# Eight experts' weights staged through DRAM instead of eleven, and an earlier logits copy, in a two-layer mixer and mixture-of-experts trunk

**Trace summary.** The page is one execution under the profiler, slowest core; times in us unless marked ns, Lnnn a source line. Parts: engine busy times, 40 slices in busy tenths (PEclk is TensorE's granted clock), DMA queues, the critical chain, the costliest instruction groups (busy, mean ns, idle before and its releaser), DMA issues.

```text
span 1800.4 us, 29426 instructions; the slowest of 8 cores (1754.6 to 1800.4 us)
## 1 busy us (share of the span) xinstructions
PE 1331.0 (74%) x9500; PEld 959.1 (53%) x9500; DVE 819.9 (46%) x1971; ACT 583.4 (32%) x916; POOL 709.7 (39%) x793
## 2 busy tenths in 40 slices
PE   2699999888825778797627897998894376789920
PEld 2577777666524445455326675776663244556610
DVE  2546574345552222243535655565645222333337
ACT  1444443333311222132114443345331122223325
POOL 1463425333434333344215443454452333345423
PEclk9798999888857978798859997899885588899965
DMA  9999999999758999789566999999997799899674
GB/s 184 144 135 135 136 136 121 134 152 143 126 93 161 262 280 264 193 155 217 102 194 82 117 135 140 140 125 151 153 152 145 122 245 282 229 275 227 115 229 202
DMA packets 72631, 302.97 MB, mean 168 GB/s; under 512 B 17815, under 2 KB 19343, under 8 KB 50176
## 3 DMA queue, kind: packets, MB, share of 16 engines
q0 software_dynamic: 39168, 164.11, 63.8%
q1 hardware_dynamic: 33024, 136.32, 25.6%
q10 hardware_dynamic: 256, 0.20, 0.0%
HBM read 353.72 MB, written 154.04 MB: 282 GB/s over the span
## 4 chain that ended last, share of the span: by engine, by line
PE 34%; DMA 26%; DVE 15%; issue 10%; POOL 5%; another core or an unknown queue 4%; ACT 3%; SPq 1%; DVEq 1%; POOLq 0%; ACTq 0%
DMA arena<-x1b,tcol 15%; PE ps L758 5%; PE ps L540 4%; PE ps L713 4%; PE ps L716 4%; DVE arena L1057 4%; PE ps L611 3%; DMA x1b<-arena 3%; DMA x1d<-arena 3%; PE ps L587 2%; DVE rsc L1060 2%; DMA arena<-x1d 2%; PE ps L490 2%; PE ps L492 2%
## 5 line engine op out<-in xcount | busy, mean ns | idle before, releaser
L1830 POOL DMA_INDIRECT x1d<-arena,tcol x96 | 153.2, 1596 | 366.2 <-ACT arena L1001 243.7
L540 PE MATMUL ps<-arena 128*128 128x256 bf16 (+1 forms) x2108 | 237.3, 274 | 0.2 <-issue 0.2
L540 PEld LDWEIGHTS ps<-arena 128*128 128x128 bf16 x2108 | 202.8, 99 | 28.6 <-issue 0.3
L713 PE MATMUL ps<-arena 128*128 128x384 bf16 (+1 forms) x1024 | 168.0, 309 | 21.5 <-DVE arena L1060 12.4
L1587 POOL TENSOR_TENSOR lnr<-lnmv,mhalf 128x1 f32<-128x1 f32 x66 | 82.4, 1248 | 239.7 <-DVE lnmv L1053 209.7
L716 PE MATMUL ps<-arena 128*128 128x384 bf16 (+1 forms) x1024 | 166.6, 307 | 9.3 <-issue 9.3
L1060 DVE TENSOR_TENSOR arena<-arena,ps 128x384 bf16<-128x384 f32 x128 | 70.6, 554 | 218.3 <-PE ps L716 218.3
L990 ACT ACTIVATE arena<-ps 128x384 f32<-128x384 f32 x128 | 62.7, 490 | 236.0 <-PE ps L713 236.0
L713 PEld LDWEIGHTS ps<-arena 128*128 128x128 bf16 x1024 | 101.7, 101 | 69.5 <-issue 28.1
L587 PE MATMUL ps<-arena 128*128 128x512 bf16 x528 | 127.4, 398 | 14.3 <-DVE arena L1057 14.3
L758 PE MATMUL ps<-arena 128*128 128x512 bf16 x512 | 135.9, 426 | 2.2 <-DVE arena L1060 2.2
(11 more groups left out here) (185 smaller groups left out, 2196.4 us busy)
## 6 DMA issues: line engine op xcount, KB each, us to landing
arena<-wst SPq DMA_DIRECT2D x66, 1024.0 KB, 24.2
wst<-w_gate POOLq DMA_DIRECT2D x22, 1024.0 KB, 50.1
wst<-w_up POOLq DMA_DIRECT2D x22, 1024.0 KB, 53.8
wst<-w_down POOLq DMA_DIRECT2D x22, 1024.0 KB, 51.9
x1d<-arena SPq DMA_DIRECT2D x33, 512.0 KB, 32.0
arena<-x1d SPq DMA_DIRECT2D x33, 512.0 KB, 10.7
arena<-w_gate POOLq DMA_DIRECT2D x10, 1024.0 KB, 20.0
arena<-w_up POOLq DMA_DIRECT2D x10, 1024.0 KB, 23.8
```

Of the source, the lines that this page charges most:

```text
L540: ins = pe.matmul(ps[:, bank, q * 256:q * 256 + n], M.Dk[cc][:, k, :], M.hb[b % 2][:, cc, k:k + n], start=k == 0, stop=k == CW - 1)
L713: ins = pe.matmul(ps[:, pg, 0:n], Wg[:, k, fc * 128:(fc + 1) * 128], xg[:, k, 0:n], start=k == 0, stop=k == 7)
L1830: pool.indirect_dma_start(out=x1d, out_offset=bass.IndirectOffsetOnAxis(ap=tcol[:, q:q + 1], axis=0), in_=yo_b[n % NYO], in_offset=None, b ...
```

**Starting point.**

| | before |
|---|---|
| median of 3 runs | 1808.25 us (1807.72 to 1841.66) |
| the profiled execution | 1802.06 us; span of its slowest core (core 1) 1800.4 us |
| spans of the 8 cores | 1754.6 to 1800.4 us, mean granted clock 0.833 to 0.847 |
| busy share: PE, DVE, POOL, ACT | 74%, 46%, 39%, 32% |
| queue q0 (GpSimd's) | 164.11 MB, 63.8% of 16 engines' span |
| queue q1 (SyncE's) | 136.32 MB, 25.6% of 16 engines' span |
| chain of waits that ended last, by engine | PE 34%, DMA 26%, DVE 15%, issue 10%, POOL 5% |
| largest step of that chain | the gather's DMA, `arena<-x1b,tcol`, 15% |
| PE idle ahead of the transposes of gathered rows (line 701) | 90.5 us, 39 times, ended by the gather's DMA |

**Computes.**

```python
for l in range(2):
    mix = hybrid_mixer(x, ...)             # x@w_in (1024->2048), gMLP gating + causal conv, @w_out
    x = layer_norm(ALPHA * x + mix, ln1_g[l], ln1_b[l])
    ffn = grouped_moe(x, ...)
    x = layer_norm(ALPHA * x + ffn, ln2_g[l], ln2_b[l])

def grouped_moe(x, w_router, router_bias, w_gate, w_up, w_down):
    scores = softmax(x @ w_router)         # 16 experts in 4 groups; best group, then top-2 in it
    combine = renormalised gates of the two chosen experts
    h = silu(x @ w_gate[e]) * (x @ w_up[e])        # 1024 -> 512, for each expert e
    return sum over e of combine[:, e] * (h @ w_down[e])
```

**Modification.** Per layer, experts 4, 5, 7, 8, 10, 11, 13 and 14 stay staged (24 units, not 33). The nine units of experts 6, 9 and 12 are loaded directly, one per turn, in turns 1 to 9, as the three of expert 15 already were in turns 10 to 12. The blocks of the mixer issue 3 or 4 DRAM casts each, in seven blocks, not eight. The two direct units that were loaded right after the last slot scatter are loaded after the first two gathers. The copy of the last block's first tile of logits moves on VectorE from the end of that step to between two parts of the last routing.

```diff
-STAGED = tuple(range(4, 15))
+STAGED = (4, 5, 7, 8, 10, 11, 13, 14)
+
+WALK = {1: 18, 2: 19, 3: 20, 4: 27, 5: 28, 6: 29, 7: 36, 8: 37, 9: 38, 10: 45, 11: 46, 12: 47}
...
-CONVERTED = (4, 4, 4, 5, 4, 4, 4, 4)
+CONVERTED = (3, 3, 4, 4, 4, 3, 3)
@@ VectorE, mixer
                         if GROUPS[g][-1] + 2 == i and i > LAST:
                             route_b(l, g)
+                            if i == LAST + 1:
+                                logits_out(l, LAST, 0)
                             route_c(l, g)
...
-                    if full(l, i - 1) and BLOCKS[i - 1][1] > 1:
+                    if full(l, i - 1) and BLOCKS[i - 1][1] > 1 and i <= LAST:
                         logits_out(l, i - 1, 0)
@@ GpSimd, mixer
                 slot_scatter(l, LAST)
-                for u in ((7, 8), (6, 7))[l]:
-                    load_unit(l, u)
@@ GpSimd, experts
                 gather(l, 0)
                 gather(l, 1)
-                for u in ((9, 10, 11), (8, 9, 11))[l]:
+                for u in ((7, 8, 9, 10, 11), (6, 7, 8, 9, 11))[l]:
                     load_unit(l, u)
                 for e in range(NE):
                     if e + 2 < NE:
                         gather(l, e + 2)
...
-                    if e in (10, 11, 12):
-                        load_unit(l, 35 + e)
+                    if e in WALK:
+                        load_unit(l, WALK[e])
                     scatter_add(l, e)
```

**Estimate beforehand.** The prediction took the expert stage's first half as bound by DMA and the mixer as not much so. 1808 + 40 lost in expert stages - 35 gained = 1813 us, called 1812; 8 in 10 between 1766 and 1852.

**Effect.** Slower: a run takes 0.84% more time than it did.

Measured in alternating runs, the changed kernel takes 1829.31 us (median) against 1813.26 us for the kernel before: ratio 1.0084, 95% interval 1.0063 to 1.0105. That is a small loss, about 15 us, clear of the noise.

The account below looks back on a forecast made before the run.

Parts of the forecast that it names:

- within 2%: Whole kernel: time changes by under 2% either way, chance 0.60; faster by over 2% 0.19, slower by over 2% 0.21.
- The expert stage is bound by DMA, and the casts add DMA time there.: Expert stage: first half at DMA share 0.92 over 206 us, TensorE waiting for gathers; nine units add 29 us DMA time per layer.
- The price of a unit.: Expert stage: 6.75 us per direct unit against 3.5 us of all engines per staged MB, so 3.25 us more each.
- The stage hides 16 us in its first half and up to 30 in its second, so that of 43 us only 20 show.: Expert stage: free DMA time hides part of the added 43 us; 20 us longer per layer, 40 in all.
- The two moved units cost 13.5 us of DMA time per layer.: Expert stage: two direct units moved out of the routing's end add 13.5 us DMA time there.
- The mixer is not bound by DMA, much: Mixers: TensorE 93.28 us busy of 100 at share 1.00 in layer 0; gains of 5 us there, 20 in layer 1.
- The end of the routing, 5 us per layer.: Routing end: slot load without two unit loads beside it, and earlier logits copy, save 5 us each, 10 in all.
- The strongest way to the other side: Mixers give 45 us, routing 10, expert stages grow 5 each as walked units fit the gathers' two-turn lead: 1763 us.
- The rival that the casts hurt by standing ahead of gathers in one in-order queue: Expert stage, raised for the experiments: place matters, so plain copies on GpSimd's queue give ratio 1.000 to 1.008; no chance given.

**Why the prediction was right: two large terms cancel, both larger than forecast.**

The main cause of the measured outcome: 18 weight units loaded with a cast in the two expert stages, where the DMA engines already hold up the gathers, cost more than the mixers gain by 18 conversions fewer. With these casts added and all conversions still made the kernel took 1.0278 times the kernel before (about +51 us; +44 without the longest of its three executions). With the fewer conversions and no casts, the nine units of a layer being copied from other converted ones, it took 0.9778 times (about -41 us). Two further units per layer, moved behind the first gathers, cost 1.0058 alone (about +11 us). The earlier logits copy saves 4 us per layer by the trace (the last router matmuls waited 5.38 us for it, then 1.13), about -8 us. Sum: 51 - 41 + 11 - 8 = +13 us; measured +0.84%, 15 us. The intervals of the first two parts are some 16 and 8 us to either side, so the sum is no sharper than that, and its closeness is in part luck. The logits copy was not run alone: with it and the two units put back, the ratio was 1.0041 against 1.0084, so the two together cost about 0.4% (8 us, and hardly known better than to 8 us), where this sum has 3 us. A second pair confirms the price of the casts: the changed kernel with the same units copied and not cast took 0.9834 times the kernel before, so the casts are worth 2.5%.

The forecast was 1812 us, 4 us above the kernel before, as the sum of 40 us lost in the expert stages and 35 gained elsewhere. It held in direction, in its verdict of "within 2%" and in its range, and its mechanism is what the runs show: DMA time taken from the mixers and added in the expert stages. That it came so near is in part luck: by the profiles the losses were 30 us larger than forecast and the gains 13 us, and the errors partly cancel. Point by point:

- **The expert stage is bound by DMA, and the casts add DMA time there.** Right. Both expert stages became 35 us longer where 20 each had been forecast, and TensorE's wait for gathers rose from 84.6 to 149.3 us (median of the 8 cores). When the same nine units per layer were plain 1 MB copies with no cast, the ratio was 0.9834 on GpSimd's queue and 0.9825 on SyncE's.
- **The price of a unit.** Somewhat low. The forecast took 3.25 us more DMA time per unit: 6.75 us for a cast load less 3.5 us per copied MB. The 6.75 us are the difference of the times to landing of three loads; these were issued 0.6 us apart, so they landed 7.3 us apart. What a unit costs beside other traffic is read from the queues' busy time (share times span, median of 8 cores). With the casts alone the first queue's rose from 1153 to 1304 us, 8.4 us for each of 18 casts, and the second's fell from 453 to 404 us, 2.7 us for each of 18 copies. Two more pairs of kernels differ in the same 18 units, cast or copied: with fewer conversions and everything else as before, and with all parts of the change. They give 6.8 and 7.6 us for a cast, 3.1 and 3.6 us for a copy. That is 4 to 6 us more per unit. (Busy time includes waiting for other packets.)
- **The stage hides 16 us in its first half and up to 30 in its second, so that of 43 us only 20 show.** This was the step that failed in sizing the loss. With the nine casts alone each expert stage was 26 us longer, nearly the whole 29 us that the forecast had for them. The delay was 16 to 18 us at turn 7 and 24 to 27 at turn 11, and only after turn 11 did it stop growing. The room in the second half was real (mean share 0.80) but out of reach: in the changed kernel seven of the nine casts of layer 0 are issued in the first half (core 1), and before, the share was at nine tenths from 778 to 844 us and near nothing only from 882 to 896 us. Not all of the measured DMA time shows as delay either (nine times 4 to 6 us is 36 to 54 us), but how much the stage absorbed, and where, stays open.
- **The two moved units cost 13.5 us of DMA time per layer.** Not more than that: moved alone they made the kernel 1.0058 times as long, 11 us over both layers (6 to 15), what they save at the end of the routing included. The delay comes in turn 1: the gather of turn 2 stands behind five units in its queue, not three (36.25 us to land with this alone, 22 to 24 before), and TensorE transposes its rows during turn 1. The trace cannot tell this place in the queue from the DMA time of the two units, which before fell into the end of the routing, where the gathers had not begun.
- **"The mixer is not bound by DMA, much", 5 us in layer 0 and 20 in layer 1.** Wrong, in size and in place. It was read from one stretch, 100 to 200 us, where TensorE was 93 us busy at a DMA share of 1.00. Between 300 and 400 us TensorE was only 84 us busy at 1.02, and a tile's store took 55.9 us to land; with the change 97 us, 0.68 and 11.6 us. With the fewer conversions alone it was 96 us busy there too, and with the casts alone, where all conversions stay, 74. By this reading a full DMA does no harm in this kernel until its backlog delays stores beyond what the ten tile buffers cover. Mixer and routing of layer 0 became 28.3 us shorter and of layer 1 20.1. Without the end of the routing (8.6 and 10.6 us on core 1, next point) that leaves 20 and 10 us for the mixers: the reverse of the forecast, though its sum of 25 was nearly met, by luck. What the 10 us of layer 1 are made of is not shown; its waits for stores hardly changed.
- **The end of the routing, 5 us per layer.** Low: in layer 0 the logits copy gave 4.25 us, the load of the slots went from 7.00 to 1.89 us and the scatter ahead of it from 6.50 to 3.47. Not all of it arrives: the slot table is written at 523.0 us, 4 us after the load has landed. On core 1, from the last residual addition of the mixer to the slot table it is 55.7 us before and 47.1 after in layer 0, 56.5 and 45.9 in layer 1.
- **The strongest way to the other side** was that the mixers gain 45 us and the walked units hide in the gathers' lead of two turns. The first half came near: mixers and routing together gave 48 us, where it had 45 and 10. The second did not come. The gathers on the chain of waits took 38 to 49 us, and two turns take about 42 us in layer 0 (turn 1 to turn 15 is 292 us before) and 36 in layer 1.

The rival that the casts hurt by standing ahead of gathers in one in-order queue fell as the main cause: plain copies at the same places cost the same as plain copies in the other queue (0.9834 and 0.9825), to about 1%, and the casts 2.5% more. The Trainium skill, "DMA: Bandwidth & Descriptors", section "Issuing engines are not separate DMA queues", says that DMAs started by the scalar, sync or gpsimd engine run on the same 16 DMA engines and interleave; by that rule the queue chosen should matter little, and these two runs agree, to about 1%. The same page, section "SWDGE vs HWDGE vs iDMA", says that a cast during a DMA can only be issued by GpSimd; no run here tries it elsewhere.

Left open: whether the cast load is dearer because it reads float32 (2 MB for 1 MB landed) or because of the conversion itself. The plain copies differ from the casts in both, and no kernel separated them.

**What to carry to other kernels.**

When work moves from one stage's DMA to another's, price both ends by removing and adding it alone: here a net of 15 us held +51 and -41. Free DMA share must be read turn by turn, up to the last transfer that is moved, and never as the mean of a half that ends in idle turns; and whether a saturated stage is harmed shows in its longest store and in TensorE's worst stretch, not in its first. Of the parts tried, the conversions saved are a gain only if the units then come as cheaply as before, and a transfer that ran in an idle gap should stay in the gap.

**What the runs showed of the hardware.**

- A 1 MB unit cast from float32 cost 7 to 8 us of all 16 DMA engines in the expert stage, beside other traffic; a plain 1 MB copy on SyncE's queue 2.7 to 3.6 us (medians of 8 cores, three pairs of kernels). Issued three together at the start of the stage, cast loads landed 7.3 us apart. From DRAM to DRAM, a conversion in the mixer cost 9 to 11 us, the dearest of the three: 18 fewer took the first queue's busy time from 1153 to 991 us, and from 1304 to 1114 us where the casts were there too.
- A DMA share of 1.00 can mean no loss at all (93.28 us of TensorE work in 100, 92.99 once the share was 0.79) or, at 1.02, a loss of 13 us in 100. The 512 KB store took 26.5 us in the first case and 55.9 in the second, and 11.6 us once the share there was 0.68.
- A plain copy did as well on GpSimd's queue as on SyncE's, 0.9834 and 0.9825, to about 1%, between gathers and scatters of the same queue.
